# A two-layer encoder step: V gathers and adds of an item placed four steps behind its U gathers and dots

### What does this kernel compute?

```python
def peer_tokens(xb, w_q, sub_keys, u_tab, v_tab):
    ...
    g = jax.nn.softmax(sc, axis=-1)
    u_sel = jnp.take(u_tab, idx, axis=0)
    hid = jnp.einsum('td,thkd->thk', xb, u_sel).astype(jnp.float32)
    a = (g * jax.nn.gelu(hid, approximate=False)).astype(xb.dtype)
    return jnp.einsum('thk,thkd->td', a, jnp.take(v_tab, idx, axis=0))
```

### What was edited?

A function gives each step the item and row of the second half of the work that stands beside it, four steps later than before. GpSimd's V gathers, VectorE's amounts, diagonals, adds and sums of a tile, and TensorE's adds go by it; U gathers, dots and ScalarE's Gelu stay at their steps. The work that needs a tile's last add is placed four steps later in the list, and the choice of who adds a row looks at the list four steps later.

```diff
+LATER = 4
...
+def second_half(j, k):
+
+    return divmod(TOPK * j + k - LATER, TOPK)
...
     def behind(item):
-        return (item + 1, ADDED + 1)
+        return (item + 1, ADDED + 1 + LATER)
...
-            here = (j + 1) * TOPK + QUARTER * q + 2
+            here = (j + 1) * TOPK + QUARTER * q + 2 + LATER
...
-                    if 0 < j <= ITEM_COUNT:
-                        n = (j - 1) * TOPK + k
+                    jv, kv = second_half(j, k)
+                    if 0 < jv <= ITEM_COUNT:
+                        n = (jv - 1) * TOPK + kv
                         if n >= NV:
                             before = steps[n - NV]
                             pool.wait_ge(*added[adder(*before)].after(before))
-                        gather(i["peer_v"], vrows, n % NV, column(j - 1, k), v_in)
+                        gather(i["peer_v"], vrows, n % NV, column(jv - 1, kv), v_in)
...
                     if j < ITEM_COUNT:
                         dot(j, k)
+                    j, k = second_half(j, k)
                     if k == ADDED and j >= 2 and ITEMS[j - 2][2] == items_in_tile(ITEMS[j - 2][1]) - 1:
...
-                    _, j, k = s
+                    j, k = second_half(*s[1:])
```

### Where does the old version spend its time?

How to read it: one execution, slowest core, us unless ns; L and a number is a source line. 1 busy time by engine, 2 the same in 40 slices (tenths; PEclk the granted TensorE clock), 3 DMA queues, 4 the chain that set the end, 5 groups by cost and what they waited for, 6 DMA issues and landing times.

```text
span 3496.7 us, 27603 instructions
## 1 busy us (share of the span) xinstructions
PE 2691.7 (77%) x7340; PEld 1250.1 (36%) x7340; DVE 2754.9 (79%) x6521; ACT 863.9 (25%) x1543; POOL 2294.8 (66%) x2198
## 2 busy tenths in 40 slices
PE   8646777989768877877877788989777777755667
PEld 4423424454423323434522234454433323222222
DVE  0288897677799998678898987888899989777661
ACT  3403312563101103144110132562210112200012
POOL 0056666566657767667777677777767777777771
PEclk9778888999889999988899999999889998887789
DMA  5279999999899999999999999999999999999993
GB/s 207 80 300 377 387 377 332 342 337 336 301 326 393 401 410 408 412 400 386 411 408 404 397 401 373 413 378 345 407 373 379 409 404 389 412 394 381 381 403 111
DMA packets 330258, 1266.54 MB, mean 362 GB/s; under 512 B 38068, under 2 KB 39092, under 8 KB 323448
## 3 DMA queue, kind: packets, MB, share of 16 engines
q0 software_dynamic: 313344, 1140.99, 84.6%
q1 hardware_dynamic: 16760, 123.79, 8.8%
HBM read 1256.96 MB, written 6.82 MB: 361 GB/s over the span
## 4 chain that ended last, share of the span: by engine, by line
PE 31%; DVE 28%; DMA 17%; POOL 10%; issue 10%; ACT 4%; DVEq 0%; ACTq 0%; SPq 0%; POOLq 0%
DMA urows<-in_peer_u,idx 11%; PE experts L1497 11%; DVE urows L1218 10%; PE bank L1470 8%; POOL urows L833 5%; DMA vrows<-in_peer_v,idx 5%; POOL vrows L833 5%; PE bank L1480 3%; PE att_out L1470 3%; DVE h L1255 2%; DVE diag L1244 2%; DVE work L1114 1%; DVE part L1180 1%; DVE work L1174 1%; DVE work L1170 1%
## 5 line engine op out<-in xcount | busy, mean ns | idle before, releaser
L1497 PE MATMUL experts<-vrows,diag 128*128 128x512 f32 (+1 forms) x2896 | 1515.0, 666 | 599.0 <-DVE diag L1244 310.5
L1218 DVE CUSTOM_DVE_ANT_0 urows<-urows,query 128x1024 f32<-128x1024 f32 x1088 | 1312.6, 1211 | 272.1 <-DMA urows<-in_peer_u,idx 239.3
L833 POOL DMA_INDIRECT urows<-in_peer_u,idx x1024 | 1102.0, 1076 | 631.9 <-DVE hid L1218 235.0
L833 POOL DMA_INDIRECT vrows<-in_peer_v,idx x1024 | 1062.0, 1037 | 437.8 <-issue 268.2
L1497 PEld LDWEIGHTS experts<-vrows,diag 128*128 128x128 f32 (+1 forms) x2896 | 553.1, 203 | 1428.1 <-issue 1042.1
L1255 DVE SCALAR_TENSOR_TENSOR h<-vrows,amount,h 128x1024 f32<-128x1024 f32 x364 | 466.6, 1282 | 0.0
L1470 PE MATMUL bank<-weights,xT 128*128 128x512 f32 (+1 forms) x944 | 427.8, 606 | 6.0 <-ACT xT L893 3.7
L1470 PEld LDWEIGHTS bank<-weights,xT 128*128 128x128 f32 (+1 forms) x944 | 165.5, 178 | 249.1 <-issue 244.2
L884 ACT ACTIVATE work<-bank 128x256 f32<-128x256 f32 (+2 forms) x74 | 31.2, 422 | 662.7 <-PE bank L1666 513.3
L1244 DVE TENSOR_TENSOR diag<-ident,amount 128x512 f32<-128x512 f32 x256 | 176.0, 688 | 3.7 <-PE experts L1497 1.3
L1480 PE MATMUL bank<-xT,weights 128*128 128x288 f32 (+2 forms) x640 | 144.0, 385 | 20.2 <-ACT work L884 8.1
(11 more groups left out here) (192 smaller groups left out, 2568.4 us busy)
## 6 DMA issues: line engine op xcount, KB each, us to landing
weights<-in_w_in SPq DMA_DIRECT2D x20, 2048.0 KB, 10.4
weights<-in_w_out SPq DMA_DIRECT2D x10, 2048.0 KB, 10.6
weights<-in_w_peer_q SPq DMA_DIRECT2D x10, 2048.0 KB, 10.7
urows<-in_peer_u,idx POOLq DMA_INDIRECT x1024, 8.3
vrows<-in_peer_v,idx POOLq DMA_INDIRECT x1024, 8.3
weights<-in_w_ple_gate SPq DMA_DIRECT2D x8, 2048.0 KB, 11.0
weights<-in_w_ple SPq DMA_DIRECT2D x4, 1024.0 KB, 7.9
weights<-in_sub_keysT SPq DMA_DIRECT2D x5, 512.0 KB, 7.1
```

What stands on the lines that cost most here:

```text
L833: pool.indirect_dma_start(out=rows[:, where, :], out_offset=None, in_=table, in_offset=bass.IndirectOffsetOnAxis(ap=index, axis=0))\
L1218: dve.tensor_tensor_reduce(row, row, query[:, :], 1.0, 0.0, ALU.mult, ALU.add, hid[:, j % 2, k:k + 1]).then_inc(dotted.sem, 1)
L1497: last = pe.matmul(experts[c][0:ROWS[t], :], diag[:, (4 * j + q) % ND, k % QUARTER, 0:ROWS[t]], vrows[:, n % NV, 512 * c:512 * c + 512], s ...
```

### What were the times without the change?

| | |
|---|---|
| median of 3 runs | 3498.64 us |
| the profiled execution | 3498.45 us, span 3496.7 us |
| TensorE matmul busy | 2691.7 us (77%) |
| VectorE busy | 2754.9 us (79%) |
| ScalarE busy | 863.9 us (25%) |
| GpSimd busy | 2294.8 us (66%) |
| gathers' queue | 1140.99 MB, 84.6% of 16 engines' span |
| HBM read and written | 361 GB/s over the span |

### What was predicted before the run?

It took the kernel as bound by transfers for much of the time (1050 to 2100 and 2450 to 3150 us). Gelu waits about -19 us, deeper pipeline +6, later layer work +1: about -12 us, 3486 us; range 3470 to 3502 us.

### Did it help?

Change in run time: +0.62%.

The changed kernel took 3519.12 us (median of 8 runs, 3517.77 to 3528.60) beside 3499.49 us for the kernel before: the ratio is 1.0062, 95% interval 1.0051 to 1.0073, so it is slower by 0.5 to 0.7%. (0.62% of 3499 us is 22 us; the two medians are 20 us apart.) Measured a second time it gave 1.0065 (1.0048 to 1.0082), while the kernel before against itself gave 1.0003 (0.9992 to 1.0013).

The account below looks back on a forecast made before the run.

Parts of the forecast that it names:

- the other side: Whole kernel: Gelu waits only become waits for row buffers and transfers, deeper pipeline and re-spread work cost 7 us or more: 3507 us; slower, 0.14.
- The deeper pipeline: V work four steps deeper: four V rows miss the early stretch and four more stand behind the last dot, +6 us.
- half-filled transfer steps and late V rows: Start and end: a full step of about 2.65 us replaced by two half-filled ones, TensorE 1.9 us a late row; +6 us.
- its term for the Gelu: VectorE's stops for Gelu and TensorE's wait for the last item's Gelu go, together about -19 us.
- a stop of TensorE there: At the end, 3417.80 to 3421.84 us: TensorE waits for the last item's Gelu and diagonal; older rows fill 4 us.
- The Gelu waits: VectorE's 20 stops for Gelu, 70.9 us in all, should go almost entirely because amounts are wanted four steps later.
- the one stop that the prediction had looked at: VectorE's 7.09 us wait for Gelu at 713 us, in the stretch with the lowest transfer share.
- the mixed stretches: 300 to 1400 us, mostly where transfers have room: about half of VectorE's 21.0 us of Gelu waits counted as won.
- The layer work spread anew: Layer work behind a tile's last add starts four steps later, at a cost of +1 us.

### Why was the prediction wrong?

It forecast 3486 us, 12 us faster; measured were 3519.12 us against 3499.49 us, 20 us slower by the medians and 22 us by the ratio of 1.0062. It named the other side (the waits turn into others while the deeper pipeline costs) with 3507 us and too small a chance, 0.14.

**The main cause: the choice of who adds each V row.** A gathered row of table V is added either by TensorE or by VectorE, and the kernel chooses this for each group of four rows from the load that its list shows nearby. The diff moves by four steps the place at which it looks, and moves the layer work that it looks at; 37 of 272 groups got other adders. With everything else of the change kept and the old choice put back, the ratio to the kernel before falls from 1.0062 to 1.0027 (intervals 1.0051 to 1.0073 and 1.0014 to 1.0041): some 12 of the 22 us. The new choice alone, in the old order, costs 0.69%. Half of the 12 us can be seen: in two windows of two items each (items 16, 17 and 50, 51; an item is one head of one tile of tokens), where VectorE is busy for over 90% of the time, it was given three more V rows of 1.28 us in each, and the windows went from 76.9 and 76.1 us to 79.5 and 80.0 us, 6.5 us together. Where the other half lies stays open. It is not the granted TensorE clock: over the whole span its mean was 0.879 and 0.884 in two traces of the change and 0.879 with the old choice put back. The kernel's estimate prices a V row on VectorE at 0.43 us (its constant DVE_ROW), where the trace has 1.28 us; no run changed this price, so whether it made the new choice the worse one is not shown. The prediction did not mention the adders: a changed line of the diff had no term in the sum.

**The deeper pipeline: about the right size, but not as it was worked out.** The prediction put +6 us on half-filled transfer steps and late V rows, and took 4 us off the end, in its term for the Gelu, for a stop of TensorE there: +2 us for the two together. The end behind the last dot (a dot is the product of a gathered U row with the query) became 92.0 and 92.6 us long in two traces, against 84.7 and 86.1 us, some 7 us. TensorE adds all V rows of the last item, 1.73 us a row with no gap, and four more of them are 7 us. The stop that was to give back 4 us was 2.25 us of idle time, because TensorE already added an older row in the rest of it; and one group of eight gate matmuls, 3.63 us, came behind the last dot. Every run with the shift has the longer end (91.4 to 92.6 us), every run without it the short one (84.6 to 86.1 us). How much of it came back as transfers no longer made ahead of the last dot wasn't measured.

**The Gelu waits: gone, but not worth 19 us.** VectorE's 70.9 us of waiting for Gelu became none, as forecast. But its waits of all kinds went from 698.2 to 708.7 us with the shift alone (V work four steps later, list and adders as before), and to 718.2 us with the whole change. Some 7 us of this rise lie in the longer end. Between the first and the last dot 62.8 us of waiting for Gelu went, and the sum of all waits still did not fall: 485.8 us before, 489.2 us with the shift alone, 497.4 us with the whole change. VectorE follows a fixed list, and where it no longer stopped for Gelu it stopped for something else: in this stretch the waits for ScalarE's attention and gate work went from 49.3 to 70.2 us (shift alone) and 81.4 us (whole change), those for U rows from 268.5 to 277.3 and 281.2 us, and the rest of it is scattered. In place of the one stop that the prediction had looked at, 7.09 us for Gelu at 713 us, stands a stop of 4.37 us for attention work at 706 us. The step that failed is counting half of the waits in the mixed stretches as time won, without asking what VectorE would wait for next. The other side, too, had the wrong successor: with the old choice of adders the kernel came out near its 3507 us (1.0027, 3508 us), but the waits went to ScalarE's work more than to transfers. With the shift and the old adders the two windows above are 1.4 and 1.8 us shorter than before (78.3 and 77.9 us); that is no gain from the Gelu, for VectorE did not wait for Gelu in them before.

**The layer work spread anew: +1 us was the wrong kind of number.** Moving only this work, with V work and adders as before, costs 0.45% (16 us); moving it together with the shift costs nothing on balance (1.0027 with it, 1.0032 without it). In single traces it adds 10 us between items 44 and 49 (260.5 against 250.3 us), with 17 more matmul records there, and takes 10 us from items 34 to 39. Order, shift and adders act together: their single costs of 0.32, 0.45 and 0.69% are more than twice the 0.62% of the whole, so the 12 us of the adders are what they cost within this change and no fixed price.

The sum that the runs give: adders +12 us, the longer end +7 us, and about +3 us for all the rest; whatever the Gelu waits gave back is in this rest and cannot be told apart.

### What carries over to other kernels?

When a static order is shifted, list everything that is computed from that order: here a load look-ahead changed 37 decisions, and that cost as much as the shift (0.35% and 0.32%). A wait that ends first on an engine with a fixed order is only won if the next instruction's input is ready by then; read the wait behind it before you count it. A deeper pipeline is paid for where it drains, at the price per step of the engine that works alone there.

### What did the runs show of the hardware?

Two traces of the unchanged kernel differ by 5.3 us at the end, and the second is as late already at item 4. From the first dot of item 2 to that of item 4, first trace, then second (window and its length in us; busy us and count of TensorE's matmuls, its weight loads, VectorE, ScalarE and GpSimd; granted clock, DMA share, GB/s):

```profile
268.20:373.10 104.90, 68.08 (x230) 36.17 (x228) 83.98 (x211) 43.69 (x73) 69.62 (x69) 0.89 0.97 374
```

```profile
268.00:378.20 110.20, 77.48 (x230) 42.02 (x228) 83.96 (x209) 43.22 (x73) 70.17 (x70) 0.82 0.93 359
```

The same 230 matmuls took 9.4 us more at a mean granted clock of 0.82 instead of 0.89, that is with more time at the lower of the two levels, and the stretch became 5.3 us longer. The Trainium skill ("TensorE: Matmul & The Clock Gate", section "What's actually happening") says that the number of matmuls that run at the lower level after a kernel's start varies between runs of one kernel; these two traces show such a spread at 268 us, far behind the start. In the kernel with the new adders and the old order the same stretch had a clock of 0.74 and took 114.3 us:

```profile
267.90:382.20 114.30, 77.43 (x218) 42.70 (x216) 87.65 (x213) 43.60 (x73) 72.10 (x70) 0.74 0.91 346
```

Here VectorE had 3.7 us more to do as well, and one trace cannot part the two. A difference of 5 us between single traces in this stretch, where TensorE is busy for 65 to 70% of the time, therefore says nothing about a change.
